# HGRN heads: the second gate reciprocal and the key factor moved behind the next weight split and the logarithm sums

### What is the reference?

```python
q, fp, i, z = split_cols(f32(pb), B_SIZES)
f = lb + (1.0 - lb) * jax.nn.sigmoid(fp)
lf = heads_first(jnp.log(f), HGRN_H)
k = heads_first((1.0 - lb) * jax.nn.sigmoid(-fp), HGRN_H)
...
a = jnp.cumsum(lf, axis=2)
rel = jnp.where(causal, a[:, :, :, None, :] - a[:, :, None, :, :], -jnp.inf)
scores = jnp.einsum('bhtk,bhsk,bhtsk->bhts', q, k, jnp.exp(rel))
```

### Which lines change?

The reciprocal of `bep` and the key factor `bk` made from it stood ahead of the split of N(2). They now stand behind the first level's arguments. The split of N(3) moves back too, from ahead of the first level's scaled operands to behind the second level's arguments. The steps are renamed to match; no operation is added or left out.

```diff
-        logit logit0 soft_inv softmax bound rest f1 f2 k f3 f log_copy log_sums end_args args0 scaled0 args1
+        logit logit0 soft_inv softmax bound rest f1 f2 f3 f log_copy log_sums end_args args0 one_minus k scaled0 args1
...
                 own("f1")
-                v.reciprocal(bef, bef)
-                V.done(v.reciprocal(bep, bep), "f2")
+                V.done(v.reciprocal(bef, bef), "f2")
                 own("f2")
-                V.done(v.tensor_scalar(bk, bep, lbv[:, 7:8], None, ALU.mult), "k")
                 V.done(v.tensor_scalar(bef, bef, lbv[:, 7:8], lbv[:, 4:5], ALU.mult, ALU.add), "f3")
...
                 level_args(0)
-                split_lo(N(3))
+                V.done(v.reciprocal(bep, bep), "one_minus")
+                own("one_minus")
+                V.done(v.tensor_scalar(bk, bep, lbv[:, 7:8], None, ALU.mult), "k")
+                own("k")
                 dve.wait_ge(evac_done, N(1) + 1)
                 level_scaled(0)
                 level_args(1)
+                split_lo(N(3))
                 dve.wait_ge(*S.after(i, "end_exp"))
```

### What did one profiled run look like?

One profiled execution on the slowest core, in us unless ns is written; L12 is line 12 of the kernel. 1 busy time (PEld: TensorE's weight loads), 2 busy tenths in 40 slices (PEclk: granted clock), 3 DMA queues, 4 the chain that ended last, 5 costly groups with the idle time before them and its releaser, 6 DMA issues.

```text
span 2358.4 us, 46095 instructions
## 1 busy us (share of the span) xinstructions
PE 2302.1 (98%) x19261; PEld 2221.8 (94%) x19261; DVE 1289.9 (55%) x1966; ACT 790.9 (34%) x1179; POOL 47.9 (2%) x71
## 2 busy tenths in 40 slices
PE   6999999999999999999999999999999999999998
PEld 5999999999999999989989989999999999999998
DVE  4444434487767776636526427455656664445354
ACT  5312221234333333324234233243334343325443
POOL 0010001000000000000000000000000000000000
PEclk9999999999999999999999999999999999999999
DMA  5322122133343343112112121131212245344465
GB/s 168 114 80 81 69 81 79 66 100 118 107 138 108 122 138 152 52 45 89 49 47 103 47 73 54 48 141 60 95 72 78 87 137 192 132 149 175 146 205 187
DMA packets 64151, 246.64 MB, mean 105 GB/s; under 512 B 8723, under 2 KB 16069, under 8 KB 45637
## 3 DMA queue, kind: packets, MB, share of 16 engines
q1 hardware_dynamic: 64020, 244.69, 29.9%
HBM read 214.49 MB, written 30.17 MB: 104 GB/s over the span
## 4 chain that ended last, share of the span: by engine, by line
PE 84%; DVE 7%; issue 3%; DMA 3%; ACT 2%; SPq 1%; DVEq 0%; POOL 0%; ACTq 0%; POOLq 0%
PE acc L937 47%; PE acc L1095 10%; PE acc L1464 6%; PE branch L1095 5%; PE branch L1189 2%; PE branch L1464 2%; PE branch L1227 2%; DMA w_raw<-in_w_stream 1%; DVE w_lo L1972 1%; ACT w_hi L1511 1%; PE branch L1182 1%; PE branch L1372 1%; DMA scratch<-in_x_all 1%; PE branch L1040 0%; DVE scratch L2361 0%
## 5 line engine op out<-in xcount | busy, mean ns | idle before, releaser
L937 PE MATMUL acc<-act_hi,w_hi 128*128 128x320 f32 (+3 forms) x3328 | 1018.7, 306 | 9.7 <-DVE w_lo L1972 7.3
L937 PE MATMUL acc<-act_lo,w_hi 128*128 128x320 f32 (+3 forms) x3328 | 987.2, 297 | 0.0
L937 PE MATMUL acc<-act_hi,w_lo 128*128 128x320 f32 (+3 forms) x3328 | 986.7, 296 | 0.0
L937 PEld LDWEIGHTS acc<-act_hi,w_hi 128*128 128x128 f32 x3328 | 628.1, 189 | 26.3 <-DVE w_lo L1972 8.8
L937 PEld LDWEIGHTS acc<-act_lo,w_hi 128*128 128x128 f32 x3328 | 628.1, 189 | 0.7
L937 PEld LDWEIGHTS acc<-act_hi,w_lo 128*128 128x128 f32 x3328 | 627.6, 189 | 0.0
L1972 DVE TENSOR_TENSOR w_lo<-w_raw,w_hi 128x2048 fp32r<-128x2048 f32 x135 | 309.1, 2290 | 280.5 <-ACT w_hi L1511 279.9
L1511 ACT ACTIVATE w_hi<-w_raw 128x2048 fp32r<-128x2048 f32 x135 | 258.7, 1916 | 177.8 <-PE branch L1464 118.3
L1464 PE MATMUL acc<-act_lo,w_hi 128*128 128x288 f32 x384 | 113.2, 295 | 0.0
L1464 PE MATMUL acc<-act_hi,w_hi 128*128 128x288 f32 x384 | 113.0, 294 | 0.0
L1464 PE MATMUL acc<-act_hi,w_lo 128*128 128x288 f32 x384 | 112.9, 294 | 0.0
(11 more groups left out here) (445 smaller groups left out, 3286.8 us busy)
## 6 DMA issues: line engine op xcount, KB each, us to landing
w_raw<-in_w_stream SPq DMA_DIRECT2D x136, 1024.0 KB, 4.9
w_raw<-in_w_stream SPq DMA_DIRECT2D x68, 512.0 KB, 5.9
gate_logits<-gate_out SPq DMA_DIRECT2D x48, 288.0 KB, 2.1
scratch<-gate_logits SPq DMA_DIRECT2D x48, 288.0 KB, 3.1
scratch<-in_x_all SPq DMA_DIRECT2D x9, 512.0 KB, 5.9
branch_rows<-branch_out SPq DMA_DIRECT2D x16, 288.0 KB, 2.2
scratch<-in_x_all SPq DMA_DIRECT2D x3, 1024.0 KB, 10.0
out_y_prompt<-scratch SPq DMA_DIRECT2D x6, 512.0 KB, 2.9
```

The lines of the kernel that those rows point to most:

```text
L937: last = mm(acc[s][:, at:at + hi - lo], a[:, s, w], b[:, k, lo:hi], start=(k == order[0] and a is whi and b is xh), stop=(k == order[-1] a ...
```

### How long did it take before?

| what | value |
|---|---|
| time, median of 3 | 2359.89 us |
| time of the profiled execution | 2361.02 us |
| its span | 2358.4 us |
| TensorE matmul busy | 2302.1 us (98%) |
| VectorE busy | 1289.9 us (55%) |
| ScalarE busy | 790.9 us (34%) |
| share of TensorE in the chain that ended last | 84% |
| granted TensorE clock, mean | 0.997 |

### What was predicted before the run?

The prediction took TensorE to bound the kernel, with two stops for VectorE in the HGRN heads. A slip of 1.28 us in each of four heads summed to 5.1 us, giving 2365.0 us, range 2361.6 to 2366.8 us.

### Faster or slower?

Slower: a run takes 0.54% more time than it did.

The kernel with the change took 2373.93 us, the median of six runs (2371.02 to 2377.79); the kernel before, run beside it, 2360.01 us (2358.07 to 2363.23). The ratio is 1.0054 with a 95% interval of 1.0043 to 1.0065: 0.5% slower. The time lies above the predicted range. The profiled execution of the changed kernel has a span of 2371.3 us, 12.9 us more than before.

The account below looks back on a forecast made before the run.

Parts of the forecast that it names:

- The wait for the low part of N(2) goes away: HGRN heads, start of N(2): TensorE's stop for that tile's low part, 4.6 us in four heads, is removed.
- TensorE only reaches its next wait earlier, and loses there what it won: First level's small products: TensorE arrives earlier, but the masked same-token scores do not, so the 4.6 us is not won.
- The moved split opens a pause of 1.28 us on VectorE: Ahead of the first scaled operands: VectorE idles for ScalarE's exponential; same-token scores slip from 1685.49 to about 1686.8 us.
- The sum: 1.28 us in each of four heads, 5.1 us: HGRN heads: TensorE loses this to the later scores, no later wait swallows it; 2365.0 us, 0.2% slower.
- The way to the other side: Exponential over a microsecond earlier, or scores not holding TensorE: 4.6 us won, 2355.3 us; faster by over 0.2%: chance 0.05.

### Why was the prediction wrong?

The main cause of the outcome is that TensorE's stop was moved and lengthened, not removed. After the weight tile's low part it waits for VectorE's masked same-token scores; these became later, since the split of N(3), which stands ahead of them in either order, no longer fills VectorE's wait for an exponential, and behind the longer stop the clock fell to half. Of the 12.9 us that the four heads lost, 5.2 are the later scores (1.30 us a head), 6.0 the half clock, and 1.7 weights that come late in the first head. The three are told apart by two runs. With a reload of 2592 KB taken out of the way of the first head's weights, the loss was 11.24 us. With TensorE also kept at work through most of its stop, it was 5.21 us. These are figures of one profiled execution of each kernel. By the medians the whole loss is 13.9 us, in the same order 6.4, 5.2 and 2.3 us. The removals were made one after the other, so in the first head, where waits hide part of the slow clock, the shares depend on the order.

- *The wait for the low part of N(2) goes away.* Right in three heads: it fell from 4.6 to 1.4 us, the remainder in the first head.
- *TensorE only reaches its next wait earlier, and loses there what it won.* Right: the wait for the same-token scores grew from 0.7 to 9.9 us.
- *The moved split opens a pause of 1.28 us on VectorE, since the exponential does not come earlier, and the scores slip by about 1.3 us.* Right: the scores came 1.29 us later in the second head. The pause itself was 1.03 us, as the moved reciprocal and key factor took 0.25 us more than at their old place, and VectorE was ready that much later for an exponential that ends when it did. With the split moved alone, and the reciprocal where it was, the four heads lost 5.87 us; so the slip comes from the split's place.
- *The sum: 1.28 us in each of four heads, 5.1 us.* This is the step that failed, by two terms that it lacked. As the price of the late scores the term itself held: 5.21 us, measured where the other two were taken away.
- The first lacking term, 6.0 us: the sum priced a stop at its length, at an unchanged clock. Before, TensorE's two stops were 1.1 and 0.2 us, and the clock stayed at 1.00. With the change there is one of 2.9 us, and the granted clock behind it was 0.50, so the same stretch of work, from the small products to the turning of the keys, took 3.93 us instead of 2.47. Ten useless matmuls in the stop, 2.48 us long, kept the clock at 1.00 and won 6.0 us in four heads. The Trainium skill, in "TensorE: Matmul & The Clock Gate", section "HAM oscillation — how this bites in real kernels", describes a kernel whose waits between bursts of matmuls bring the clock down each time, so that the cost is paid once a burst. The trace agrees, with 0.50 after the stop in every head where it stood still for 2.9 us.
- The second, 1.7 us: the sum took the second head for all four. In the first, the split of N(2) can't start before its weights are there, and they come behind the 2592 KB reload. VectorE waited 4.36 us for them, and the reciprocal, which had filled that time, then came on top: the head lost 4.8 us. Its clock fell as well, behind a stop of 1.95 us for the key factor. With the reload moved away it lost 2.8, like the others.

The way to the other side that was named, an exponential over a microsecond earlier, did not occur: it ended 16.88 us after the head's first gate operation, 16.89 before.

### What carries over to other kernels?

When an engine stops twice in a row for the same queue, price both stops before the work ahead of the first is moved back: the work that is moved can still stand ahead of the second, as it did here. Two short stops can be cheaper than one long one of about the same sum, as TensorE's clock may fall behind the long one: here stops of 1.1 and 1.5 us in one head left it at 1.00, and one of 2.9 us was followed by 0.50. Read the granted clock there, and look whether other work can be put into the stop. And read every repetition of a loop, the first above all: what fills a wait for a late load there looks like a plain delay in the others.

### What did the runs show of the hardware?

How long TensorE stood still did not alone decide whether its clock fell. With the reciprocal moved alone, it fell after stops of 1.9 to 2.0 us in three heads and did not after one of 1.9 us in the fourth. With the split moved alone, a stop of 2.1 us in the first head was not followed by a fall, nor were those of 1.4 to 1.5 us in the others. A stop of 2.9 us was followed by a fall in all seven heads that had one. But in the run with the reload late and the added matmuls, another of 2.94 us stands just behind the heads (it ends at 1943.92 us), and the clock stayed at 1.00 up to 1956 us; with the reciprocal moved alone, the stop at the same place was 3.03 us, and the clock fell to 0.50. So the price of a stop of two to three microseconds can't be read from its length alone, and what else decides it stays open.

A heavy weight load did not slow the matmuls: in the kernel before, at 426 GB/s between 1684.5 and 1686 us, the clock was 1.00 and products of 320 columns took 0.31 us as elsewhere, and in the run with the reciprocal moved alone they were slow at a clock of 0.50 with no traffic.

And the same reciprocal of 128 by 592 was 3.79 us right behind another one and 3.85 us behind other work.
